# Layer 0's attention scores for two heads in three rounded passes, with Q's weight splits moved from VectorE to accumulating DMAs

## Chip, cores, metric

One core of a Trainium2 chip runs the whole program. The time is the device time of one execution in microseconds (us); the span is the time from the first to the last instruction in the profile of one execution.

## What is computed

An encoder trunk of two layers on x of 512 tokens by 1024 channels, float32. In each layer h is x after an RMS norm, scaled and shifted by values that come from the condition c; one projection h @ w_in feeds three groups of heads, whose outputs are joined and go through w_out; then a gated feed-forward block (2816 wide). What matters here is the attention group: four heads, two components of 64 channels each.

```python
q = apply_rope(rms_norm(q, q_g), cos, sin) * (QK_HEAD_DIM ** -0.5)
k = apply_rope(rms_norm(k, k_g), cos, sin)
s = jnp.einsum("bqhcd,bkhcd->bhcqk", qb, k)      # per head h and component c
p = jax.nn.softmax(s, axis=-1)
w = p[:, :, 0] - lam * p[:, :, 1]
o = jnp.einsum("bhqk,bkhe->bqhe", w, v)
```

The other two groups are a 31-tap depthwise convolution of a gated input (its taps run on VectorE, 62 instructions a layer) and a short gated convolution of three taps.

## The kernel before

Weights stream from HBM in units of 128 x 1024 (512 KB), numbered in the order of use; layer 0 has units 0 to 7 for the convolution's input (even) and K (odd), 8 to 11 for Q (`U_Q`), 12 to 15 for V (`U_V`), 16 to 21 for the short gate (`U_B`), then w_out, gate and up, down. SyncE loads a unit into one of two raw buffers (lines 428 to 453). ScalarE copies it to a rounded high half (`split_hi`, L581). The low half is made in one of two ways. For most units VectorE subtracts the high half from the raw data (`split_lo`, L880). For the units in `BY_DMA` ScalarE writes minus the raw data, rounded, into the low buffer (L583), and POOL issues a DMA that adds the unit from HBM to it (`add_raw`, L468 to L471). A product then takes three rounded passes: high by high, low by high, high by low (L1369 to L1371, L1430 to L1432). TensorE waits for a unit's low half in `weights_split` (L1359): on VectorE's semaphore or on that of the adding DMA. Both halves have four slots, and ScalarE's `step(u)` waits until unit u is used before it splits unit u + 4. SyncE's load of unit u + 2 waits for whoever read unit u's raw buffer last: VectorE, or ScalarE's negative copy.

Every engine follows an order written out by hand. In layer 0's mixer, which the change is about:

- ScalarE (L770 to L798): the gate's sigmoids and a table load ahead of `step(6)`, `step(7)`, then K's squares (L633), K's reciprocal root, `step` for units 8 to 11, Q's squares, its root, `step` for V's units with the copies of V, the copies of K transposed (L650) and of Q transposed (L654).
- VectorE (L1190 to L1270): the splits of the units ahead; at `s == 7` K's sums of squares (L1029), a Newton step and K's rotation (L1059 to L1073) over `s` 7 to 9; convolution taps where `TAPS_UNIT[0]` puts them, `{9: 4, 10: 6, 13: 2, 14: 7, 15: 6}`; lambda's products at `s == 10`; Q's sums at `s == 11` and Q's rotation over `s` 11 to 13. In layer 1 it then makes the low halves of K and Q transposed (`k_low` L1075, `q_low` L1081), four each. Then a loop over 16 tiles (head by block of 128 queries): row maximum (L1090), reciprocal of the row sums (L1097), the mix of the two components (L1105), and taps by `TAPS_TILE`.
- TensorE (L1505 to L1650): Q's and V's units, K's transposes (L1519) inside V's last unit, Q's transposes (L1531), the short gate in parts of six products (`b_part`), the scores (`scores(it)`). Layer 0 does the scores as full float32 products of 64 rows (L1577), layer 1 in three rounded passes (L1571). Ahead of the loop layer 0's order is `queries_t, b_part(0), scores(0), scores(1), b_part(1..3)`, and layer 1's `b_part(0), b_part(1), queries_t, b_part(2), scores(0), b_part(3), scores(1)`.
- POOL (L511 to L542): loads of modulation rows (`ada_load`), `rope_tables(0)` (L500), four more `ada_load`, the adds for units 12 to 19, then the attention's small factors and further adds and loads.

`ps` is PSUM, eight banks of 512 columns. The mixer's buffers lie over those of the feed-forward block.

Of the kernel before, what the change touches and what calls it, by code (L numbers as in the profile page):

```python
# [7 lines left out]
F32 = mybir.dt.float32  # L8
# [6 lines left out]
P = 128  # L15
# [41 lines left out]

DMA_FIRST, DMA_END = U_V, U_OUT + RING
DMA_MORE = (U_OUT + 6, U_GU + 2)
BY_DMA = (*range(DMA_FIRST, DMA_END), *range(*DMA_MORE), *range(UNITS + DMA_FIRST, UNITS + DMA_END))  # L60


def lo_by_dma(u):
# [42 lines left out]
R_Q, R_K, R_L = 0, DQ, 2 * DQ  # L106
N_ROW = 6 * DQ

PROBS = 3
N_TILES = HEADS * NT  # L110
N_TAPS = CC * TAPS_A
N_SHORT = CC * (TAPS_B + 1)


TAPS_UNIT = ({9: 4, 10: 6, 13: 2, 14: 7, 15: 6}, {3: 4, 4: 6, 5: 6, 6: 6, 9: 4, 10: 6})
TAPS_TILE = ((4, 4, 4, 3, 1, 4, 4, 3, 2, 4, 4, 0, 0, 0, 0, 0), (4, 3, 4, 3, 2, 4, 4, 3, 2, 1, 0, 0, 0, 0, 0, 0))


# [42 lines left out]
def encoder_kernel(nc, x_in, c_in, pos_in, freq_in, pcol_in, rows_in, ada_in, w_in, out):  # L161
    ctx = ExitStack()
    with ctx:
        top = [nc.sbuf_base]

        def place(name, shape, dt=F32, at=None):

            size = 4 * int(np.prod(shape[1:]))
            size += -size % 32
            if at is None:  # L170
                at = top[0]
                top[0] += size
            return nc.alloc_sbuf_tensor_at(name, shape, dt, offset=at), at + size

        def sb(name, shape, dt=F32):
            return place(name, shape, dt)[0]
# [14 lines left out]
        raw = sb("raw", [P, RAW, UE])  # L191
        w_hi = sb("w_hi", [P, RING, UE], F32R)
        w_lo = sb("w_lo", [P, RING, UE], F32R)
        rstd = sb("rstd", [P, 2, T])
        wa = sb("work_a", [P, 2, T])
        wb = sb("work_b", [P, 2, T])
        sq_base = top[0]
        sq_sum = sb("sq_sum", [P, T])
        c_b = sb("c_b", [P, D])
        tabs = sb("tabs", [P, 4, NT, DQ])  # L200
        trig = sb("trig", [P, 3, NT, HALF])
        ident = sb("ident", [P, P])
# [49 lines left out]
        c_row, _ = place("c_row", [1, D], at=spare_base)  # L252
        q_lo, k_lo_at = place("q_t_lo", [P, HEADS, T], F32R, at=spare_base)
        k_lo, _ = place("k_t_lo", [P, HEADS, T], F32R, at=k_lo_at)
        lam_prod, at = place("lam_prod", [P, 2 * L, DQ], at=at)
        assert at <= gu_end, "the mixer's buffers fit gu"

# [162 lines left out]
        @block.sync  # L420
        def _(sp):
            sp.dma_start(c_row[:], c_in).then_inc(s_c, 16)
            sp.dma_start(pos_i[:], pos_in).then_inc(s_pos, 16)
            sp.dma_start(freq[:], freq_in.partition_broadcast(P)).then_inc(s_fr, 16)
            for i in range(KC // 2):
                sp.dma_start(xT[:, 2 * i:2 * i + 2, :], x_in[:, 2 * i:2 * i + 2, :]).then_inc(s_x[i], 16)
            sp.dma_start(pcol[:], pcol_in).then_inc(s_pc, 16)
            for j in range(RAW):
                if j == 1:
                    ada_landed(sp, 0)  # L430
                sp.dma_start(raw[:, j, :], w_in[j]).then_inc(s_raw[j], 16)
            begin = RAW
            for l in range(L):

                end = UNITS * l + DMA_FIRST
                if begin < end:
                    made = lo_by_vector(begin - 1) - begin
                    with sp.Fori(begin // RAW, end // RAW) as i:
                        for j in range(RAW):
                            sp.wait_ge(s_wlo, RAW * i + (j - RAW + 1 + made))  # L440
                            sp.dma_start(raw[:, j, :], w_in[RAW * i + j]).then_inc(s_raw[j], 16)
                begin = (UNITS * l + DMA_END if l else DMA_MORE[1]) + RAW
                for u in range(end, begin):
                    if lo_by_dma(u - RAW):
                        sp.wait_ge(s_nhi, dma_units(u - RAW))
                    else:
                        sp.wait_ge(s_wlo, lo_by_vector(u - RAW))
                    sp.dma_start(raw[:, u % RAW, :], w_in[u]).then_inc(s_raw[u % RAW], 16)
            made = lo_by_vector(begin - 1) - begin
            with sp.Fori(begin // RAW, L * UNITS // RAW) as i:  # L450
                for j in range(RAW):
                    sp.wait_ge(s_wlo, RAW * i + (j - RAW + 1 + made))
                    sp.dma_start(raw[:, j, :], w_in[RAW * i + j]).then_inc(s_raw[j], 16)
            for n in range(KC):

                sp.wait_ge(s_xnew, 2 * KC * (L - 1) + KC + n + 1)
                sp.dma_start(out[n], xT[:, n, :]).then_inc(s_store, 16)
            sp.wait_ge(s_store, 16 * KC)
# [3 lines left out]
        def _(pool):  # L462
# [70 lines left out]
            pool.wait_ge(s_trig, 3)  # L533
            rope_tables(0)

            pool.wait_ge(s_acc, M_MID)
            for m in range(M_MID, M_MID + 4):
                ada_load(m)
# [38 lines left out]
        def _(act):  # L577
# [69 lines left out]

            def copy_k_t(l, h):
                act.wait_ge(s_ktr, HEADS * l + h + 1)
                act.activation((k_r if l else k_t)[:, h, :], ps[:, h, :], ACT.Copy).then_inc(s_kt, 1)  # L650

            def copy_q_t(l, h):
                act.wait_ge(s_qtr, HEADS * l + h + 1)
                act.activation((q_r if l else q_t)[:, h, :], ps[:, h, :], ACT.Copy).then_inc(s_qt, 1)  # L654

            def exps(l, it):
                I = N_TILES * l + it
# [216 lines left out]
        def _(dve):  # L874
# [197 lines left out]
                dve.wait_ge(s_rot, 2 * E + 2)  # L1072
                dve.tensor_tensor(qk[:, X, t], ta[:, e % 2], tb[:, e % 2], ALU.add).then_inc(s_rope, 1)  # L1073

            def k_low(h):  # L1075

                dve.wait_ge(s_kt, HEADS + h + 1)
                dve.tensor_tensor(k_lo[:, h, :], ps[:, h, :], k_r[:, h, :].bitcast(F32),
                                  ALU.subtract).then_inc(s_klo, 1)

            def q_low(h):  # L1081

                dve.wait_ge(s_qt, HEADS + h + 1)
                dve.tensor_tensor(q_lo[:, h, :], ps[:, h, :], q_r[:, h, :].bitcast(F32),
                                  ALU.subtract).then_inc(s_qlo, 1)

            def row_max(l, it):
# [79 lines left out]
            for l in range(L):  # L1167
# [66 lines left out]
                                              ALU.mult).then_inc(s_lam, 1)  # L1234
                        dve.wait_ge(s_lam, 2 * L)

                if l:
                    for h in range(HEADS):
                        k_low(h)
                    for h in range(HEADS):  # L1240
                        q_low(h)
                row_max(l, 0)
                row_inverse(l, 0)
                for it in range(N_TILES):
# [113 lines left out]
        def _(pe):  # L1358
# [117 lines left out]
            for l in range(L):  # L1476
# [46 lines left out]
                def queries_t():  # L1523

                    pe.wait_ge(s_rope, 2 * NT * (l + 1))
                    for hd in range(HEADS):
                        pe.wait_ge(s_kt, HEADS * l + hd + 1)
                        if l:
                            pe.wait_ge(s_klo, hd + 1)
                        for tt in range(NT):  # L1530
                            tr = pe.transpose(ps[:, hd, tt * P:(tt + 1) * P], qk[:, 1, tt, hd * P:(hd + 1) * P],  # L1531
                                              ident[:])
                        tr.then_inc(s_qtr, 1)
# [20 lines left out]
                def scores(it):  # L1554
                    hd, qt = divmod(it, NT)
                    if it < 2:

                        pe.wait_ge(s_qt, HEADS * l + 2 * it + 2)
                        pe.wait_ge(s_kt, HEADS * (l + 1))
                        if l:  # L1560
                            pe.wait_ge(s_klo, HEADS)
                            pe.wait_ge(s_qlo, 2 * it + 2)
                    else:

                        pe.wait_ge(s_exp, 2 * (N_TILES * l + it - 1))
                    if l:
                        cols = slice(qt * P, (qt + 1) * P)
                        for i, (q, k) in enumerate(((q_r, k_r), (q_lo, k_r), (q_r, k_lo))):
                            for comp in range(2):
                                r = slice(DQ * comp, DQ * (comp + 1))  # L1570
                                mm = pe.matmul(ps[:, 2 * (it % 2) + comp, :], q[r, hd, cols], k[r, hd, :],  # L1571
                                               start=i == 0, stop=i == 2)
                        mm.then_inc(s_scores, 1)
                        return
                    for comp in range(2):
                        r = slice(DQ * comp, DQ * (comp + 1))
                        mm = pe.matmul(ps[:, 2 * (it % 2) + comp, :], q_t[r, hd, qt * P:(qt + 1) * P],  # L1577
                                       k_t[r, hd, :], start=True, stop=True)
                    mm.then_inc(s_scores, 1)
# [28 lines left out]
                    units_by_chunk([U + U_OUT + s for s in range(3)], B_OUT, CHUNKS, s_yhi, s_y, KC * l,  # L1608
                                   range(b0, b1))

                if l == 0:
                    queries_t()
                    b_part(0)
                    scores(0)
                    scores(1)
                    for i in range(1, 4):
                        b_part(i)
                else:
                    b_part(0)
                    b_part(1)  # L1620
                    queries_t()
                    b_part(2)
                    scores(0)
                    b_part(3)
                    scores(1)
                for it in range(N_TILES):
                    if 0 < it < 2 * N_B - 1:
                        b_part(2 * it + 2)
# [135 lines left out]
```

## Time and profile before

| | |
|---|---|
| three runs | 1218.41, 1219.93, 1221.58 us; median 1219.93 |
| profiled execution | 1218.52 us, span 1216.7 us |
| mean granted TensorE clock | 0.992 |
| TensorE matmul busy | 97% of the span |
| VectorE, ScalarE, POOL busy | 58%, 41%, 10% |
| HBM read | 172.52 MB |

The profile has one execution. Busy shares are of the span; a timeline line gives an instruction's start, its duration, engine, source line and operands; a chain line gives what the end of the execution waited for at that time. PE is TensorE, DVE is VectorE, ACT is ScalarE, SP is SyncE.

### The profile page before, as it was taken

What the parts mean: (1) busy time and instruction counts of PE and PEld (TensorE: products, weight loads), DVE (VectorE), ACT (ScalarE), POOL (GpSimd) and SP (SyncE); (2) the same over time, 40 slices, a digit from 0 to 9 for tenths busy, and PEclk for the clock granted to TensorE, in tenths of its full rate; (3) what the DMA queues carried; (4) which work ended last, traced back from release to release, by engine and by line L of the source; (5) the groups of instructions that cost most, each with busy time, mean ns of one, the idle gap of its engine ahead of it and who ended that gap; (6) DMA issues with size and microseconds to landing.
All of it is one profiled execution on the core that took longest, in us unless ns stands there. A gap on an engine that the chain in (4) does not pass through costs nothing.

```text
span 1216.7 us, 14288 instructions
## 1 busy us (share of the span) xinstructions
PE 1182.3 (97%) x5130; PEld 928.9 (76%) x5130; DVE 707.8 (58%) x1020; ACT 492.9 (41%) x730; POOL 123.8 (10%) x195
## 2 busy tenths in 40 slices
PE   8999999889999999999989999999999999999998
PEld 6787555668888888888868876567888888888887
DVE  7989988876556433466666969746533333333321
ACT  4555778443232322322242557873423232322220
POOL 2411322211002000111000113100000000000000
PEclk9999999889999999999999999999999999999999
DMA  8787445957565232677413664313223223233332
GB/s 307 246 233 167 89 85 175 332 168 230 187 203 185 92 103 88 261 256 244 143 62 116 156 143 102 73 35 123 86 87 103 97 93 103 86 103 104 104 103 86
DMA packets 48939, 175.17 MB, mean 144 GB/s; under 512 B 5697, under 2 KB 5825, under 8 KB 48898
## 3 DMA queue, kind: packets, MB, share of 16 engines
q1 hardware_dynamic: 30386, 107.13, 26.6%
q0 software_dynamic: 18512, 67.51, 19.9%
q8 instruction: 23, 0.38, 0.1%
q14 instruction: 18, 0.15, 0.0%
HBM read 172.52 MB, written 2.10 MB: 144 GB/s over the span
## 4 chain that ended last, share of the span: by engine, by line
PE 81%; DVE 10%; ACT 5%; issue 2%; DMA 2%; SPq 0%; DVEq 0%; ACTq 0%
PE ps L1369 21%; PE ps L1371 21%; PE ps L1370 21%; PE ps L1399 3%; PE ps L1430 2%; PE ps L1432 2%; PE ps L1431 2%; DVE uc L997 2%; ACT prob L663 2%; DVE neg_max L1090 1%; PE ps L1602 1%; PE ps L1403 1%; PE ps L1415 1%; PE ps L1416 1%; PE ps L1420 1%
## 5 line engine op out<-in xcount | busy, mean ns | idle before, releaser
L581 ACT ACTIVATE w_hi<-raw 128x1024 fp32r<-128x1024 f32 x196 | 207.6, 1060 | 567.0 <-PE ps L1371 485.0
L880 DVE TENSOR_TENSOR w_lo<-raw,w_hi 128x1024 fp32r<-128x1024 f32 x164 | 201.2, 1227 | 263.6 <-ACT w_hi L581 263.4
L1369 PE MATMUL ps<-h_hi,w_hi 128*128 128x512 f32 x848 | 335.8, 396 | 5.7 <-DMA w_lo<-w_stream 5.7
L1371 PE MATMUL ps<-h_lo,w_hi 128*128 128x512 f32 x848 | 331.4, 391 | 0.0
L1370 PE MATMUL ps<-h_hi,w_lo 128*128 128x512 f32 x848 | 331.2, 391 | 0.0
L1369 PEld LDWEIGHTS ps<-h_hi,w_hi 128*128 128x128 f32 x848 | 159.8, 188 | 51.1 <-issue 12.8
L1371 PEld LDWEIGHTS ps<-h_lo,w_hi 128*128 128x128 f32 x848 | 159.7, 188 | 33.7
L1370 PEld LDWEIGHTS ps<-h_hi,w_lo 128*128 128x128 f32 x848 | 159.9, 189 | 31.8
L1369 PE MATMUL ps<-gu_hi,w_hi 128*128 128x512 f32 x352 | 136.9, 389 | 0.0
L1370 PE MATMUL ps<-gu_hi,w_lo 128*128 128x512 f32 x352 | 136.9, 389 | 0.0
L1371 PE MATMUL ps<-gu_lo,w_hi 128*128 128x512 f32 x352 | 136.9, 389 | 0.0
L1317 DVE TENSOR_TENSOR work_b<-ps,work_a 128x512 f32<-128x512 f32 x44 | 30.4, 691 | 115.7 <-PE ps L1371 92.3
L997 DVE SCALAR_TENSOR_TENSOR uc<-ua,pcol,uc 128x512 f32<-128x512 f32 x120 | 83.3, 743 | 0.0
L1369 PEld LDWEIGHTS ps<-gu_hi,w_hi 128*128 128x128 f32 x352 | 66.1, 188 | 13.8
L1370 PEld LDWEIGHTS ps<-gu_hi,w_lo 128*128 128x128 f32 x352 | 66.1, 188 | 13.7
L1371 PEld LDWEIGHTS ps<-gu_lo,w_hi 128*128 128x128 f32 x352 | 66.1, 188 | 13.7
L1430 PE MATMUL ps<-w_hi,h_hi 128*128 128x512 f32 x192 | 75.1, 391 | 0.2 <-DVE w_lo L880 0.2
L1432 PE MATMUL ps<-w_hi,h_lo 128*128 128x512 f32 x192 | 74.7, 389 | 0.0
L1431 PE MATMUL ps<-w_lo,h_hi 128*128 128x512 f32 x192 | 74.7, 389 | 0.0
L663 ACT ACTIVATE prob<-ps,neg_max 128x512 f32<-128x512 f32 x64 | 43.4, 684 | 31.1 <-DVE neg_max L1090 31.1
L1151 DVE SCALAR_TENSOR_TENSOR xT<-ps,mod,xT 128x512 f32<-128x512 f32 x32 | 24.0, 750 | 50.3 <-PE ps L1371 47.9
L471 POOL DMA_DIRECT2D w_lo<-w_stream x32 | 28.1, 879 | 185.8 <-ACT w_lo L583 185.8
(183 smaller groups left out, 1342.9 us busy)
## 6 DMA issues: line engine op xcount, KB each, us to landing
raw<-w_stream SPq DMA_DIRECT2D x196, 512.0 KB, 3.3
w_lo<-w_stream POOLq DMA_DIRECT2D x32, 512.0 KB, 7.8
ada_ring_gu<-ada POOLq DMA_DIRECT2D x28, 512.0 KB, 4.1
ada_ring_late<-ada POOLq DMA_DIRECT2D x28, 512.0 KB, 4.7
ada_ring_first<-ada POOLq DMA_DIRECT2D x16, 512.0 KB, 5.6
ada_ring_mid_a<-ada POOLq DMA_DIRECT2D x12, 512.0 KB, 8.2
ada_ring_mid_b<-ada POOLq DMA_DIRECT2D x12, 512.0 KB, 8.6
xT<-x_t SPq DMA_DIRECT2D x4, 512.0 KB, 5.7
```

What stands on the lines that cost most here:

```text
L581: act.activation(w_hi[:, u % RING, :], raw[:, u % RAW, :], ACT.Copy).then_inc(s_whi, 1)
L663: act.activation(prob[:, it % PROBS, comp, :], ps[:, 2 * (it % 2) + comp, :], ACT.Exp, bias=neg_max[:, it, comp:comp + 1], accum_out=row_s ...
L880: dve.tensor_tensor(w_lo[:, u % RING, :], raw[:, u % RAW, :], w_hi[:, u % RING, :].bitcast(F32), ALU.subtract).then_inc(s_wlo, 1)
L997: dve.scalar_tensor_tensor(uc[:, c, :], ua[:, c, j:j + T], w, uc[:, c, :], ALU.mult, ALU.add).then_inc(s_tap, 1)
L1317: dve.tensor_tensor(wb[:, f, :], ps[:, j, :], wa[:, f, :], ALU.mult).then_inc(s_pr, 1)
L1369: pe.matmul(dst, whi, rhs[0][:, n, :], start=start, stop=False)
L1370: pe.matmul(dst, wlo, rhs[0][:, n, :], start=False, stop=False)
L1371: return pe.matmul(dst, whi, rhs[1][:, n, :], start=False, stop=stop)
L1399: pe.matmul(ps[:, bank, :], wp[:, u % RING, n * P:(n + 1) * P], h_hi[:, n, :], start=b == 0 and wp is w_hi, stop=False)
L1430: pe.matmul(ps[:, bank, :], hs[0], ws[0], start=n == 0, stop=False)
L1431: pe.matmul(ps[:, bank, :], hs[0], ws[1], start=False, stop=False)
L1432: return pe.matmul(ps[:, bank, :], hs[1], ws[0], start=False, stop=n == KC - 1)
```

## The change

Layer 0's heads 0 and 1 take the three rounded passes; heads 2 and 3 stay in float32. Their low halves lie over the rope tables and over the norm's root buffer. Q's four units of layer 0 join those whose low half is made by DMA. Taps: four more before Q's sums, the six after the last V unit gone, three between K's and Q's low halves. TensorE's order ahead of the loop becomes layer 1's.

```diff
-BY_DMA = (*range(DMA_FIRST, DMA_END), *range(*DMA_MORE), *range(UNITS + DMA_FIRST, UNITS + DMA_END))
+BY_DMA = (*range(U_Q, DMA_END), *range(*DMA_MORE), *range(UNITS + DMA_FIRST, UNITS + DMA_END))
...
+HEADS_IN_PARTS = (2, HEADS)
+LOWS_BEFORE = (0, HEADS_IN_PARTS[0])
...
-TAPS_UNIT = ({9: 4, 10: 6, 13: 2, 14: 7, 15: 6}, {3: 4, 4: 6, 5: 6, 6: 6, 9: 4, 10: 6})
+TAPS_BETWEEN = 3
+TAPS_UNIT = ({9: 6, 10: 8, 13: 3, 14: 5}, {3: 4, 4: 6, 5: 6, 6: 6, 9: 4, 10: 6})
...
+        q_lo0, _ = place("q_t_lo_first", [P, HEADS_IN_PARTS[0], T], F32R, at=tabs_base)
+        k_lo0, _ = place("k_t_lo_first", [P, HEADS_IN_PARTS[0], T], F32R, at=rstd_base)
...
-                end = UNITS * l + DMA_FIRST
+                end = UNITS * l + (DMA_FIRST if l else U_Q)
...
             rope_tables(0)
 
+            for u in range(U_Q, U_V):
+                add_raw(u)
             pool.wait_ge(s_acc, M_MID)
             for m in range(M_MID, M_MID + 4):
                 ada_load(m)
...
-                act.activation((k_r if l else k_t)[:, h, :], ps[:, h, :], ACT.Copy).then_inc(s_kt, 1)
+                act.activation((k_r if h < HEADS_IN_PARTS[l] else k_t)[:, h, :], ps[:, h, :], ACT.Copy).then_inc(s_kt, 1)
...
-                if l:
-                    for h in range(HEADS):
-                        k_low(h)
-                    for h in range(HEADS):
-                        q_low(h)
+                for h in range(HEADS_IN_PARTS[l]):
+                    k_low(l, h)
+                if l == 0:
+                    conv_a_taps(l, TAPS_BETWEEN)
+                for h in range(HEADS_IN_PARTS[l]):
+                    q_low(l, h)
                 row_max(l, 0)
...
                         pe.wait_ge(s_kt, HEADS * l + hd + 1)
-                        if l:
-                            pe.wait_ge(s_klo, hd + 1)
+                        if hd < HEADS_IN_PARTS[l]:
+                            pe.wait_ge(s_klo, LOWS_BEFORE[l] + hd + 1)
...
-                        if l:
-                            pe.wait_ge(s_klo, HEADS)
-                            pe.wait_ge(s_qlo, 2 * it + 2)
+                        lows = HEADS_IN_PARTS[l]
+                        pe.wait_ge(s_klo, LOWS_BEFORE[l] + lows)
+                        pe.wait_ge(s_qlo, LOWS_BEFORE[l] + min(2 * it + 2, lows))
...
-                    if l:
+                    if hd < HEADS_IN_PARTS[l]:
                         cols = slice(qt * P, (qt + 1) * P)
-                        for i, (q, k) in enumerate(((q_r, k_r), (q_lo, k_r), (q_r, k_lo))):
+                        ql, kl = (q_lo, k_lo) if l else (q_lo0, k_lo0)
+                        for i, (q, k) in enumerate(((q_r, k_r), (ql, k_r), (q_r, kl))):
...
-                if l == 0:
-                    queries_t()
-                    b_part(0)
-                    scores(0)
-                    scores(1)
-                    for i in range(1, 4):
-                        b_part(i)
-                else:
-                    b_part(0)
-                    b_part(1)
-                    queries_t()
-                    b_part(2)
-                    scores(0)
-                    b_part(3)
-                    scores(1)
+                b_part(0)
+                b_part(1)
+                queries_t()
+                b_part(2)
+                scores(0)
+                b_part(3)
+                scores(1)
```

## Rows read from the trace of the kernel before

**Rows 1.** The page's first part: busy time, share of the span, instructions.
```profile
PE 1182.3 (97%) x5130; PEld 928.9 (76%) x5130; DVE 707.8 (58%) x1020; ACT 492.9 (41%) x730; POOL 123.8 (10%) x195
```
**Rows 2.** Windows of layer 0's attention: length, busy PE, PEld, DVE, ACT, POOL, clock, DMA.
```profile
130.00:140.00 10.00, 9.60 (x44) 5.81 (x42) 9.55 (x16) 7.46 (x16) 3.17 (x4) 1.00 0.55 117
...
150.00:160.00 10.00, 10.00 (x44) 6.19 (x42) 9.75 (x16) 7.46 (x17) 3.42 (x3) 1.00 0.55 130
```
**Rows 3.** The chain that ended last, layer 0 ahead of the attention: start, us, what.
```profile
65.93 2.36 DVE w_lo L880 x2
68.29 2.39 DVE qk_ss L1029 x4
...
84.51 5.29 DVE uc L997 x8
...
90.98 2.39 DVE qk_ss L1029 x4
...
103.37 0.69 DVE tn L1059
...
106.25 5.36 DVE uc L997 x9
...
116.58 1.15 DVE neg_max L1090
```
**Rows 4.** TensorE's timeline: scores in layer 0 and layer 1, layer 1's end of V.
```profile
143.28 1.13 PE L1577 MATMUL ps<-k_t,q_t 64*128 64x512 f32 x4
144.34 0.50 PE L1369 MATMUL ps<-h_hi,w_hi 128*128 128x512 f32 x1
...
715.18 0.39 PE L1369 MATMUL ps<-h_hi,w_hi 128*128 128x512 f32 x1
...
748.92 0.51 PE L1571 MATMUL ps<-k_t_hi,q_t_hi 64*128 64x512 f32 x2
...
749.82 0.50 PE L1369 MATMUL ps<-h_hi,w_hi 128*128 128x512 f32 x1
```
**Rows 5.** VectorE's timeline in layer 1: low halves of Q, first row maximum.
```profile
719.17 2.48 DVE L1084 TENSOR_TENSOR q_t_lo<-ps,q_t_hi 128x512 fp32r<-128x512 f32 x4 [4.68 <-ACT q_t_hi L654]
722.16 1.22 DVE L1090 TENSOR_REDUCE neg_max<-ps 128x2 f32<-128x1024 f32 x1 [0.50 <-PE ps L1571]
```
**Rows 6.** TensorE's timeline in layer 0: Q's first product, K's transposes, Q's transposes.
```profile
64.86 0.39 PE L1430 MATMUL ps<-w_hi,h_hi 128*128 128x512 f32 x1
...
105.66 1.91 PE L1519 MATMUL ps<-ident,qk 128*128 128x128 f32 x16
...
110.16 1.91 PE L1531 MATMUL ps<-ident,qk 128*128 128x128 f32 x16
```
**Rows 7.** The low halves of the weights from 55 to 130 us: ns min/median/max, landings.
```profile
L583 ACT ACTIVATE w_lo<-raw x9: 1042/1044/1065, 72.9 to 128.1; 128x1024 fp32r<-128x1024 f32 x9
...
DMA to landing us min/median/max: 7.6/7.9/8.6
```
**Rows 8.** ScalarE's timeline: splits of units 10 and 11, K's first squares.
```profile
64.74 2.01 ACT L581 ACTIVATE w_hi<-raw 128x1024 fp32r<-128x1024 f32 x2
66.65 1.06 ACT L633 ACTIVATE work_a<-ps 128x512 f32<-128x512 f32 x2
```
**Rows 9.** POOL's timeline: its first instruction after the rope tables.
```profile
60.36 2.17 POOL L466 DMA_DIRECT2D ada_ring_mid_a<-ada  x4
```
**Rows 10.** Line 471, the 32 adding DMAs of the whole run.
```profile
DMA to landing us min/median/max: 6.4/7.8/12.0
```
**Rows 11.** A window at the start of layer 1; columns as in rows 2.
```profile
624.00:628.00 4.00, 3.29 (x8) 2.67 (x9) 3.74 (x6) 2.28 (x4) 0.00 (x0) 0.57 0.34 129
```
**Rows 12.** TensorE's timeline: first products after two long waits, in brackets.
```profile
237.00 0.79 PE L1369 MATMUL ps<-h_hi,w_hi 128*128 128x512 f32 x1 [5.66 <-DMA w_lo<-w_stream]
...
624.71 0.77 PE L1415 MATMUL ps<-h_hi,w_hi 128*128 128x512 f32 x1 [3.18 <-ACT h_hi L619]
```

More of the change, by code:

```diff
@@ L193, in encoder_kernel @@
         w_lo = sb("w_lo", [P, RING, UE], F32R)
+        rstd_base = top[0]
         rstd = sb("rstd", [P, 2, T])
@@ L199, in encoder_kernel @@
         c_b = sb("c_b", [P, D])
+        tabs_base = top[0]
         tabs = sb("tabs", [P, 4, NT, DQ])
@@ L649, in copy_k_t @@
                 act.wait_ge(s_ktr, HEADS * l + h + 1)
-                act.activation((k_r if l else k_t)[:, h, :], ps[:, h, :], ACT.Copy).then_inc(s_kt, 1)
+                act.activation((k_r if h < HEADS_IN_PARTS[l] else k_t)[:, h, :], ps[:, h, :], ACT.Copy).then_inc(s_kt, 1)
             def copy_q_t(l, h):
                 act.wait_ge(s_qtr, HEADS * l + h + 1)
-                act.activation((q_r if l else q_t)[:, h, :], ps[:, h, :], ACT.Copy).then_inc(s_qt, 1)
+                act.activation((q_r if h < HEADS_IN_PARTS[l] else q_t)[:, h, :], ps[:, h, :], ACT.Copy).then_inc(s_qt, 1)
             def exps(l, it):
@@ L1073, in qk_rotate, with k_low, q_low @@
                 dve.tensor_tensor(qk[:, X, t], ta[:, e % 2], tb[:, e % 2], ALU.add).then_inc(s_rope, 1)
-            def k_low(h):
-                dve.wait_ge(s_kt, HEADS + h + 1)
-                dve.tensor_tensor(k_lo[:, h, :], ps[:, h, :], k_r[:, h, :].bitcast(F32),
+            def k_low(l, h):
+                dve.wait_ge(s_kt, HEADS * l + h + 1)
+                dve.tensor_tensor((k_lo if l else k_lo0)[:, h, :], ps[:, h, :], k_r[:, h, :].bitcast(F32),
                                   ALU.subtract).then_inc(s_klo, 1)
-            def q_low(h):
-                dve.wait_ge(s_qt, HEADS + h + 1)
-                dve.tensor_tensor(q_lo[:, h, :], ps[:, h, :], q_r[:, h, :].bitcast(F32),
+            def q_low(l, h):
+                dve.wait_ge(s_qt, HEADS * l + h + 1)
+                dve.tensor_tensor((q_lo if l else q_lo0)[:, h, :], ps[:, h, :], q_r[:, h, :].bitcast(F32),
                                   ALU.subtract).then_inc(s_qlo, 1)
```

## The prediction

> **What bounds the kernel now.** I read the page's busy shares first, then the slices of layer 0's mixer, then the chain that ended last in time, and last the timelines of the engines at its joints. TensorE is busy 97% of the span [rows 1]: what makes it wait or adds to its queue is the time. In the attention of layer 0 there are two regimes [rows 2]. In the slice at 130 us VectorE works 9.55 of 10 us and TensorE has 9.60; in the slice at 150 us TensorE has all 10 us, with VectorE close behind. The chain [rows 3] tells what decides when this stage starts: from 65.93 us to 116.58 us it is nearly all VectorE, with no gap: two splits of Q's weights, K's sums of squares, K's rotation, ten taps and the lambda work, Q's sums at 90.98, Q's rotation until 106.25, nine taps, six more, and only then the first row maximum at 116.58. TensorE meanwhile runs full on the Q and V units, so VectorE's queue up to this maximum is one runner and TensorE's queue up to the first scores is the other.
>
> **The scores.** A tile's scores in layer 0 start at 143.28 and the next product starts at 144.34: 1.06 us. Layer 1 has the three rounded passes already: 748.92 to 749.82, 0.90 us [rows 4]. So a tile gains 0.16 us, eight tiles 1.3 us of TensorE's time at most. The tiles are 0 to 7. Tiles 0 and 1 stand ahead of the loop, 2 to 6 are computed where VectorE sets the pace, and only tile 7 lies in the stretch where TensorE is full. I count 0.16 us for it, 0.1 for the rest: -0.2 us. A score pass runs no longer on ScalarE or VectorE, whose maximum and exponentials read the same banks.
>
> **The low halves of K and Q.** Four more subtractions on VectorE, ahead of the first maximum. Layer 1 does four of them in 2.48 us [rows 5], so four cost 2.5 us. The three taps between them and the other taps that move are only moved: 25 before the maximum in both kernels (22 in units and 3 between, against 25 in units). But four of them pass Q's sums and rotation, so these start 4 x 0.66 = 2.6 us later (0.66 from eight taps in 5.29 us, [rows 3]). They take nothing at the maximum; they matter if TensorE waits for Q's normalised values before K's transposes (the last of them starts at 103.37 [rows 3], the transposes at 105.66 [rows 6]: slack 1.6 us, less than the delay; but see the late weights).
>
> **Q's splits leave VectorE.** Four subtractions of 1.23 us go. Units 8 and 9 were split before VectorE waited for the gate anyway: worth nothing. Units 10 and 11 are the 2.36 us at 65.93 [rows 3]. But in their place ScalarE makes a negative copy per unit, 1.04 us each [rows 7], and its queue has both splits ahead of K's squares: splits at 64.74, squares at 66.65 [rows 8]. The squares move to 66.65 + 1.92 = 68.57, the first is there at 69.15, and VectorE, which started its sums at 68.29, starts 0.9 us later in spite of 2.4 us less work. The copies of units 8 and 9 lie in gaps of ScalarE.
>
> **VectorE's runner, summed.** Sums start +0.9; four subtractions +2.5; so the second low half of Q ends at 116.5 + 3.4 = 119.9 us. Now a step that was hidden: before, the scores of tile 0 were long there when VectorE came to the maximum; now they wait for Q's low halves. That adds their 0.9 us and some 0.15 us of hand-over: first maximum at 121.0 us, +4.5 us.
>
> **TensorE's runner.** Unit 8 of the weights is the first of Q, begun at 64.86 us with no pause after K's last product [rows 6]. Its low half is now an accumulating DMA from POOL. ScalarE's negative copy is ready by about 58 us, but POOL's queue has the rope tables ahead; its next instruction, now the first of four loads of modulation rows, starts at 60.36 us [rows 9], and the add takes that place. The nine adds of this stretch landed 7.6 to 8.6 us after issue [rows 7], all 32 of the run 6.4 to 12.0 with a median of 7.8 [rows 10]. So unit 8 is complete at 66.8 to 72.4, and I take 68.2, from the median and the nearest rows: TensorE stands still 3.3 us (bounds 1.9 and 7.5). Units 9, 10 and 11 are issued at about 61.3, 66.8 and 68.7 and needed at 73.6, 79.1 and 84.5: in time, with nothing to pay. The four modulation loads, 2 MB, start 9 us later at POOL; they are read after the attention, so nothing waits, though they now share the engines with unit 12's add, which has over 10 us to spare. SP's raw loads for units 10 to 13 wait for the negative copies instead of VectorE; these end within 0.5 us of the old subtractions, so I cost them at nothing; if they are late, ScalarE's split for unit 12 is what waits.
>
> By the fit of two microseconds plus size over 436 GB/s in the Trainium skill (DMA: Bandwidth & Descriptors, section "Anatomy of one DMA — SWDGE (gpsimd) path"), 512 KB would land in 3.2 us, at 63.6, and there would be no wait at all; by that price alone the result would be the second case below. Every accumulating transfer of this trace took at least twice that.
>
> A wait of this length has a second price. After TensorE waited 3.18 us at the start of layer 1 [rows 12], the slice of 4 us from there shows a granted clock of 0.57 [rows 11], that is a stretch at 1.2 GHz; after the 5.66 us wait for an accumulated half, products come at half speed too (0.79 us for the first record, where full clock shows 0.5 [rows 4, 12]). In the 624 us slice 43% of 4 us is missing, 1.7 us of product time. I take 1.6 us, with 0 as the lower bound (the wait may be shorter) and 2.8 as the upper.
>
> Q and V then end at 110.16 [rows 6] + 3.3 + 1.6 = 115.1 us. The new order of layer 0 (two parts of the short gate, Q's transposes, a part, scores) is layer 1's. There it took from the end of V at 715.18 to the first maximum at 722.16, 7.0 us [rows 4, 5], set by TensorE. So the first maximum comes at 122.1 us: +5.6 us against 116.5. This is later than VectorE's 121.0, so it decides. K's transposes, now at 110.6, no longer meet Q's normalising, which ends at about 107.6. The 3.3 us and the 4.5 us are not to be added: the runners are parallel.
>
> **After the first maximum.** VectorE's load per tile is unchanged and fills the slice, TensorE's is full from tile 4 on; neither can catch up, so the delay goes through. Sum: +5.6 - 0.2 = +5.4 us. On the profiled execution (span 1216.7, own time 1218.52) that is 1223.9; the median of the three runs, 1219.93, is 1.4 above it, so I forecast 1225.3 us. A measurement of this kernel tells about 0.3% (3.7 us) from no change; the forecast is 0.44%.
>
> **Rivals.** (a) VectorE leads: unit 8 lands sooner, or the clock doesn't fall. For it: the lower bound of 6.4 us gives a wait of 1.9 us. Then +4.5 - 0.2: 1224.2 us. The skill's shorter transfer ends here too. Chance 0.27. (b) Unit 8 lands near the upper bound (12.0 us): wait 7.5, V ends at 120 us, +10 us, 1230. Against it: rows 7. Chance 0.07. (c) Not slower: the delay is swallowed further on. TensorE waits 5.66 us at 237 us for an accumulated half [rows 12]. If those transfers were paced by something that does not move with the attention, up to 5.4 us would vanish there: about 1219.9. It decides if the loads of modulation rows at 187 us and later keep their places. Against it: POOL issues them only after the sixteenth tile's scores, and the unit's raw load follows VectorE's split in the same queue. Chance 0.12. (d) TensorE alone sets the stage, VectorE's chain being shadowed, and the transfer is early: then layer 1's order from V's end gives 110.16 + 7.0 = 117.1, +0.6, less the scores: 1220.3. It needs both runners wrong. Chance 0.06. Faster by over 0.3% would need more than all eight tiles' 1.3 us; no row gives it. I leave 0.03 for that.
>
> **The numbers.** The forecast has 0.45. Slower by over 0.3%: forecast, (b) and most of (a), 0.74. Within: (c), (d) and the rest of (a), 0.22. Faster 0.04. The range, 1221.5 to 1230.0: the lower end cuts off (c) and (d), the upper takes in transfers up to about 11 us. Within the slower cases alone 1223.5 to 1230.
>
> **What would show it.** A wait of TensorE for the accumulated half of unit 8 near 65 us, of about 3 us, with a granted clock below 1 behind it; K's sums on VectorE at about 69.2; Q's sums near 94.5; the first row maximum at 121 to 123 us; score triples of 0.90 us in tiles 0 to 7; the twelfth tile's scores 5 us later than before. I am wrong if TensorE runs through at 65 us and the maximum still comes before 119 us, or if the maximum is late but the wait at 237 us shrinks by as much.

## The result and the profile after

The changed kernel took 1224.03 us (median of 7 runs, 1221.8 to 1225.11) against 1218.96 for the kernel before in the same comparison: ratio 1.0037, 95% interval 1.0025 to 1.0049, that is 4.5 us slower (3.0 to 6.0). A second comparison gave 1.0045 (1.0032 to 1.0058). The profiled execution took 1224.03 us with a span of 1222.2, 5.5 us longer than before's span.

The chain that ended last, changed kernel, layer 0 ahead of the attention (start, us, what):

```profile
59.51 7.76 DMA raw<-w_stream
67.35 1.06 ACT w_hi L594
68.41 0.95 ACT w_lo L596
69.35 0.49 ACT work_a L646
69.97 2.48 DVE qk_ss L1042 x4
...
86.26 7.95 DVE uc L1010 x12
...
95.38 2.39 DVE qk_ss L1042 x4
...
110.65 4.05 DVE uc L1010 x7
...
116.25 1.29 DVE k_t_lo_first L1091 x2
117.54 1.98 DVE uc L1010 x3
119.52 1.21 DVE q_t_lo_first L1097 x2
120.87 0.99 PE ps L1586 x6
121.88 1.24 DVE neg_max L1103
```

Beside [rows 3]: K's sums start 1.7 us later (68.29 before), Q's 4.4 us later (90.98), and the first row maximum comes at 121.88 instead of 116.58. That is 5.3 us of the span's 5.5; behind it only tenths are gained or lost between these two profiles. The chain goes over VectorE, and its head is new: a raw load that took 7.76 us (unit 11's) and ScalarE's two copies of that unit stand ahead of the squares.

TensorE's timeline, changed kernel, at the joints of [rows 6] and at the scores:

```profile
67.10 0.76 PE L1444 MATMUL ps<-w_hi,h_hi 128*128 128x512 f32 x1 [2.27 <-DMA w_lo<-w_stream]
67.66 0.63 PE L1445 MATMUL ps<-w_lo,h_hi 128*128 128x512 f32 x1
...
109.66 1.91 PE L1533 MATMUL ps<-ident,qk 128*128 128x128 f32 x16
...
114.16 0.39 PE L1383 MATMUL ps<-h_hi,w_hi 128*128 128x512 f32 x1
...
117.09 2.10 PE L1545 MATMUL ps<-ident,qk 128*128 128x128 f32 x16
...
120.87 0.50 PE L1586 MATMUL ps<-k_t_hi,q_t_hi 64*128 64x512 f32 x2 [0.29 <-DVE q_t_lo_first L1097]
```

The window behind the wait, its columns as in [rows 2]:

```profile
68.00:72.00 4.00, 4.00 (x13) 3.11 (x12) 2.02 (x4) 3.30 (x6) 2.35 (x5) 0.68 0.72 201
```

TensorE waits for unit 8's low half, 2.27 us, and its first products behind the wait run at 1.2 GHz (0.43 us from start to start instead of 0.23; the granted clock of the window is 0.68). V ends at 114.16, where the short gate's first product (L1383) starts, 4.0 us later than before. But at 120.87 it is TensorE that waits, 0.29 us, for VectorE's low halves of Q. So both queues came almost together, VectorE last.

POOL's timeline, changed kernel, from the end of the rope tables:

```profile
57.33 0.88 POOL L519 TENSOR_TENSOR tabs<-trig,rows 128x128 f32<-128x128 f32 x2
58.15 0.89 POOL L482 DMA_DIRECT2D w_lo<-w_stream  x1
59.79 0.88 POOL L482 DMA_DIRECT2D w_lo<-w_stream  x1 [0.74 <-ACT w_lo L596]
```

The rope tables ended 2.2 us sooner than in [rows 9], so the add was issued at 58.15; it landed after 8.9 us, just ahead of the product at 67.10. A tile's scores take what was forecast. At tile 7 they take 1.06 us in float32 [rows 4] and 0.89 us in three passes, by the chain of the changed kernel:

```profile
148.75 0.89 PE ps L1586 x6
149.64 0.43 PE ps L1383
```

### The profile page after: what moved, and what is told of

It reads as the page before. It is cut to its first block, busy times and chain, and to the rows that moved or that the text cites. A ratio compares the mean times of both kernels' runs of the same rounds, so it can differ in the third digit from the quotient of the medians.

```text
span 1222.2 us, 14317 instructions
## 1 busy us (share of the span) xinstructions
PE 1183.5 (97%) x5146; PEld 931.8 (76%) x5146; DVE 705.5 (58%) x1020; ACT 496.8 (41%) x734; POOL 125.1 (10%) x199
## 4 chain that ended last, share of the span: by engine, by line
PE 79%; DVE 11%; ACT 6%; issue 2%; DMA 2%; ACTq 0%; DVEq 0%
PE ps L1383 21%; PE ps L1384 21%; PE ps L1385 21%; PE ps L1413 3%; DVE uc L1010 2%; PE ps L1445 2%; PE ps L1444 2%; PE ps L1446 2%; ACT prob L676 2%; DVE neg_max L1103 1%; PE ps L1617 1%; PE ps L1417 1%; DMA raw<-w_stream 1%; DVE ada_ring_first L946 1%; DVE w_lo L893 1%
## 5 line engine op out<-in xcount | busy, mean ns | idle before, releaser
L893 DVE TENSOR_TENSOR w_lo<-raw,w_hi 128x1024 fp32r<-128x1024 f32 x160 | 196.3, 1227 | 262.1 <-ACT w_hi L594 262.0
L1383 PE MATMUL ps<-h_hi,w_hi 128*128 128x512 f32 x848 | 335.9, 396 | 5.6 <-DMA w_lo<-w_stream 5.6
L1383 PEld LDWEIGHTS ps<-h_hi,w_hi 128*128 128x128 f32 x848 | 159.9, 189 | 48.5 <-issue 10.0
L1383 PE MATMUL ps<-gu_hi,w_hi 128*128 128x512 f32 x352 | 136.9, 389 | 0.0
L1383 PEld LDWEIGHTS ps<-gu_hi,w_hi 128*128 128x128 f32 x352 | 66.1, 188 | 13.6
L482 POOL DMA_DIRECT2D w_lo<-w_stream x36 | 31.6, 879 | 189.6 <-ACT w_lo L596 188.1
```

The costliest lines, as they stand in the source:

```text
L482: pool.dma_start(w_lo[:, u % RING, :], w_in[u], accum_op=ALU.add).then_inc(s_wadd[u % RING], 16)
L893: dve.tensor_tensor(w_lo[:, u % RING, :], raw[:, u % RAW, :], w_hi[:, u % RING, :].bitcast(F32), ALU.subtract).then_inc(s_wlo, 1)
L1383: pe.matmul(dst, whi, rhs[0][:, n, :], start=start, stop=False)
```

## The experiments

Theory A, at first, was the prediction's: TensorE's late unit 8 and VectorE's queue are parallel, and the later sets the end. Rival B: the transfers are hidden and help VectorE, the low halves alone cost the time. After the first four runs A became A2: VectorE's queue leads. Each time below is a ratio to the kernel before, run beside it, with its 95% interval, and the same in us. A profile shows one execution, and executions of one kernel differ by 1 to 7 us, so the times are compared by their medians and the profiles are read for the path only. "The first maximum" is VectorE's first row maximum of layer 0; before, it started at 116.49 us on VectorE's timeline.

**1. Q's splits back on VectorE.**

```diff
-BY_DMA = (*range(U_Q, DMA_END), ...
+BY_DMA = (*range(DMA_FIRST, DMA_END), ...
-            for u in range(U_Q, U_V):
-                add_raw(u)
```

SyncE's loop over the units split by VectorE ends at unit 12 again.

> The changed kernel with Q's four units split by VectorE again; scores, taps and order stay changed. Theory A (two queues run in parallel up to the first row maximum, TensorE's behind the late half of unit 8 and VectorE's behind ScalarE's negative copies and the raw load of unit 11, and the later of them sets the end): K's sums start at 68.3 us as before, Q's low halves end at about 119.0, the first row maximum comes at about 120.1 us instead of 121.9, TensorE has no wait at 65 us and no slow clock behind it; the time is 1.8 us below the changed kernel's, 3.4 us above the kernel before. Rival B (the transfers are hidden and take 2.4 us off VectorE, the extra low halves alone cost the time): the time is that of the changed kernel or up to 2.4 us above it.

Measured 1.0026 (1.0014 to 1.0039), +3.2 us. Close to A's 3.4 in time, but the profile is not A's (it is that of the slowest of ten executions, 1225.12 us). TensorE's and VectorE's timelines of this run:

```profile
108.92 3.23 PE L1531 MATMUL ps<-ident,qk 128*128 128x128 f32 x16 [3.36 <-DVE tn L1070]
```
```profile
70.29 1.27 DVE L1040 TENSOR_REDUCE qk_ss<-work_a 128x8 f32<-128x512 f32 x2
...
122.17 1.23 DVE L1101 TENSOR_REDUCE neg_max<-ps 128x2 f32<-128x1024 f32 x1 [1.14 <-PE ps L1584]
```

With no adding DMA for Q, K's sums still start at 70.3: unit 11's raw load landed in 7.8 us here too, beside POOL's four modulation loads, which this time began at 58.9 instead of 60.4. So a slow raw load needs only early traffic from POOL, of either kind. And without the wait at 65 us TensorE comes early to K's transposes and waits 3.36 us for Q's normalised values, which the late sums and the four moved taps delay, and comes out of it at a granted clock of 0.50. In the changed kernel the late unit covers this.

**2. Only the DMA splits, on the kernel before.** The edit is the reverse of the last one, made on the old kernel.

> The kernel before with Q's four units of layer 0 split by accumulating DMAs, nothing else. Theory A: TensorE waits 2 to 3.5 us near 65 us and runs at a granted clock of half for a stretch behind it, V ends near 114.2; K's sums start near 70.0; the first row maximum comes at 118.5 to 119.5 us instead of 116.5, and the time is 2 to 3 us above the kernel before. Rival B: the first maximum comes 1 to 2.4 us sooner than before and the time is at or below the kernel before.

Measured 1.001 (1.0002 to 1.0019), +1.2 us (0.2 to 2.3): the sign of A, half its size. TensorE's wait was 1.55 us with full clock behind it, K's sums started at 69.23, the first maximum came at 117.76. Against B, which had the time at or below that of before: 4.9 us less work on VectorE made nothing faster.

**3. No three-pass scores.**

```diff
-HEADS_IN_PARTS = (2, HEADS)
+HEADS_IN_PARTS = (0, HEADS)
```

All scores of layer 0 are plain float32; the waits for low halves go with them, and the two buffers keep their size.

> The changed kernel with all four heads of layer 0 in plain float32 and no low halves of K and Q; transfers, taps and order stay changed. Theory A: VectorE has 2.5 us less and is ready at about 118.2, but TensorE's queue from the end of V (114.2) still takes 7 us, so the first row maximum comes at about 121.3 us and the time is only 0 to 0.5 us below the changed kernel's. Rival B: the first maximum comes 2.5 to 3.4 us sooner, and the time falls by as much.

Measured 1.0026 (1.0016 to 1.0035), +3.2 us; first maximum at 120.31, 1.6 sooner than in the changed kernel, where A gave 0.6 and B 2.5 or more. TensorE's timeline shows why A was off:

```profile
67.14 0.50 PE L1444 MATMUL ps<-w_hi,h_hi 128*128 128x512 f32 x1 [2.30 <-DMA w_lo<-w_stream]
```

The wait is as long as the changed kernel's 2.27 us, yet the product behind it takes 0.50 us, not 0.76: the clock did not fall (granted 1.00 throughout). TensorE led this run: it started the scores at 119.13, and VectorE waited 1.94 us for them.

**4. Only the scores, on the kernel before.** Heads 0 and 1 in three passes with their low halves; splits, taps and order old.

> The kernel before with the three rounded passes for heads 0 and 1 of layer 0 and their low halves, nothing else (taps, order and splits as before). Theory A: VectorE's four subtractions put the last low half of Q at 119.0 us, the scores of tile 0 wait for it, the first row maximum comes at about 120.1 us, and the time is 3.4 us above the kernel before. Rival B says the same here. A third view (the shorter passes pay for the low halves): the time is within 0.5 us of the kernel before.

Measured 1.0068 (1.0053 to 1.0084), +8.3 us: more than twice every theory. TensorE's timeline:

```profile
117.54 3.65 PE L1543 MATMUL ps<-ident,qk 128*128 128x128 f32 x16 [7.00 <-DVE k_t_lo_first L1089]
...
122.52 0.50 PE L1584 MATMUL ps<-k_t_hi,q_t_hi 64*128 64x512 f32 x2
```

I had counted the four subtractions (2.5 us) as a sum on VectorE. They are a chain over three engines: Q's transposes overwrite the banks that K's low halves are read from, K's low halves stood behind 15 taps, and Q's copies, low halves and scores then follow one by one. The first maximum comes at 123.53, 7.0 us late. So the moved taps and the new order, which cost time without the scores (run 3 against run 2: +3.2 against +1.2), give back some 5 us with them (run 1 against this one: +3.2 against +8.3). Which of the two gives it is not shown; runs 7 and 8 undo one each, beside the DMA splits.

**5. The changed kernel again.** No edit.

> The changed kernel once more, beside the next three on one chip. Both theories: 4 to 5 us above the kernel before. If the wait for unit 8's low half near 65 us comes out at some 2.3 us again, it tells by this second profile whether the granted clock falls behind a wait of this length each time.

Measured 1.0045 (1.0032 to 1.0058), +5.5 us. TensorE's timeline:

```profile
67.45 0.50 PE L1444 MATMUL ps<-w_hi,h_hi 128*128 128x512 f32 x1 [2.06 <-DMA w_lo<-w_stream]
89.81 0.50 PE L1444 MATMUL ps<-w_hi,h_hi 128*128 128x512 f32 x1 [0.30 <-DMA w_lo<-w_stream]
...
117.44 2.10 PE L1545 MATMUL ps<-ident,qk 128*128 128x128 f32 x16 [1.08 <-DVE k_t_lo_first L1091]
```

No slow clock this time, so TensorE ends V at 113.48, 0.7 us sooner, and it only waits longer for VectorE, 1.08 us at Q's transposes: the first maximum is at 122.23, no sooner. It is 0.35 us later, as are K's sums (70.32 against 69.97). So VectorE leads the changed kernel here.

**6. Only units 10 and 11 by DMA** (`range(U_Q + 2, ...)` in both places).

> The changed kernel with units 8 and 9 split by VectorE and only 10 and 11 by accumulating DMAs. Theory A2 (VectorE's queue, behind ScalarE's negative copies and the raw load of unit 11, leads to the first row maximum; TensorE's wait for unit 8 lies beside it): no wait of TensorE near 65 us, K's sums still at 69 to 70.3 us, TensorE waits 2 to 3.4 us at K's transposes instead, the first row maximum stays at 121 to 122.2 us, and the time is that of the changed kernel within 1 us. Theory A1 (the late half of unit 8 leads): the first maximum comes 1 to 2 us sooner and the time falls by as much.

Measured 1.0044 (1.0031 to 1.0057), +5.4 us. The time is the one that A2 gave, but the run does not test A2, because TensorE led it by another late unit. TensorE's timeline and the adds issued from 72 to 80 us in this run:

```profile
90.90 0.80 PE L1444 MATMUL ps<-w_hi,h_hi 128*128 128x512 f32 x1 [3.64 <-DMA w_lo<-w_stream]
```
```profile
DMA to landing us min/median/max: 15.4/15.9/16.4
```

V's first unit, 12, is late by 3.64 us: its add was queued behind the four modulation loads that the change had put off, and took 16.4 us (unit 13's 15.4). Behind the wait the granted clock is 0.50. VectorE waited 2.43 us for the copies of Q transposed and 1.68 us for the scores, and the first maximum comes at 124.17.

**7. TensorE's old order** in the changed kernel: `queries_t()`, `b_part(0)`, `scores(0)`, `scores(1)`, then the three other parts.

> The changed kernel with TensorE's order ahead of the loop as before (Q's transposes first, then one part, two scores, three parts). Theory A2: Q's transposes stand before K's low halves are read out of the banks and wait 2 to 3 us from V's end; the low halves of Q are VectorE's, so the first row maximum stays within 1 us of the changed kernel's, the parts behind the scores make TensorE about 1 us late at the first tile, and the time is 0 to 1.5 us above the changed kernel's. Rival (the order costs TensorE nothing): no such wait and the same time.

Measured 1.0037 (1.0025 to 1.005), +4.5 us; first maximum at 122.17. The wait is there, 3.77 us for K's low halves at Q's transposes, with a granted clock of 0.50 behind it, and it is not free: VectorE waits 2.28 us for the scores, and the first maximum stands 53.0 us behind K's sums instead of run 5's 51.9. K's sums started 1.2 us sooner than in run 5 (69.14), which hides this 1.1 us in the profile. By the time, run 7 can't be told from run 5.

**8. The old places of the taps** in the changed kernel.

```diff
-TAPS_BETWEEN = 3
-TAPS_UNIT = ({9: 6, 10: 8, 13: 3, 14: 5}, ...
+TAPS_BETWEEN = 0
+TAPS_UNIT = ({9: 4, 10: 6, 13: 2, 14: 7, 15: 6}, ...
```

> The changed kernel with the taps where they were (10, 2, 7, 6 and none between K's and Q's low halves). Theory A2: K's low halves come behind fifteen taps at about 118.3 us, Q's transposes wait for them about 2 us, Q's low halves and the scores follow in series, the first row maximum comes near 123.8 us, and the time is 1.5 to 2.5 us above the changed kernel's. Rival (the place of the taps is free, since their number up to the maximum is the same): the same time within 0.5 us.

Measured 1.0052 (1.0039 to 1.0064), +6.3 us; Q's transposes wait 3.06 us for K's low halves, first maximum at 122.92. K's sums started at 69.19 here, so the maximum stands 53.7 us behind them, 1.8 us more than in run 5, as A2 had it. The times differ by only 0.8 us, less than A2's 1.5 to 2.5, and their intervals overlap: by the times it is not settled.

**9. K's squares first, on the kernel before.** ScalarE squares K, and VectorE sums it, ahead of the splits of units 10 and 11.

```diff
                         act.preload_act_table_set("natural_log_exp_and_others")
+                        if l == 0:
+                            act.wait_ge(s_unit, U + N_AK)
+                            qk_square(l, 0)
                     step(U + s)
...
                         conv_input(l)
+                        if l == 0:
+                            qk_sums(l, 0)
                     split_lo(U + s + RING)
...
```

At their old places both calls stay for layer 1 alone.

> The kernel before with K's squares on ScalarE and K's sums on VectorE ahead of the splits of units 10 and 11. Theory A2 (VectorE's queue from K's sums on leads to the first row maximum, in the kernel before too): the sums start near 65.5 us instead of 68.3, the Newton step near 70 instead of 71.3, the first row maximum comes at 115.0 to 115.5 instead of 116.5 (TensorE's queue stands at 115.0), and the time is 1.0 to 1.4 us below the kernel before. Rival (the stage's start does not carry to the end): the first maximum comes sooner, the time does not move.

Measured 0.9981 (0.997 to 0.9992), 2.3 us faster than the kernel before. VectorE's timeline:

```profile
65.89 1.28 DVE L1033 TENSOR_REDUCE qk_ss<-work_a 128x8 f32<-128x512 f32 x2 [1.53 <-ACT work_a L633]
...
70.54 0.18 DVE L1041 TENSOR_TENSOR newton<-qk_rs 128x32 f32<-128x32 f32 x1
...
115.67 1.21 DVE L1094 TENSOR_REDUCE neg_max<-ps 128x2 f32<-128x1024 f32 x1
```

The sums start 2.3 us sooner and the maximum 0.8 us sooner than in the profile of before. The time gained 1.0 to 3.7 us by its interval, more than the 0.8 us of the maximum; what gives the rest is not shown. The rival, by which the time does not move, falls.

**10. The same, with the modulation loads later.**

```diff
-            pool.wait_ge(s_acc, M_MID)
-            for m in range(M_MID, M_MID + 4):
-                ada_load(m)
             for u in range(U_V, U_B + RING):
                 add_raw(u)
+            pool.wait_ge(s_acc, M_MID)
+            for m in range(M_MID, M_MID + 4):
+                ada_load(m)
```

> The same, and POOL's four loads of modulation rows stand behind the adds for V and the first four units of the short gate. Theory A2: unit 11's raw load lands in 3 to 5 us in every execution, ScalarE's split of it no longer waits; first maximum and time as in the run before or up to 0.5 us lower. Rival (the loads are now late where they are read): VectorE waits for them near 197 us and the time is above the run before.

Measured 0.9985 (0.9975 to 0.9996), -1.8 us: the same as run 9. Landings of the raw loads issued from 58 to 64 us, in run 9 and in run 10:

```profile
DMA to landing us min/median/max: 3.2/5.4/7.5
```
```profile
DMA to landing us min/median/max: 3.2/3.3/3.4
```

The raw load is quick once POOL's traffic is gone, and it buys nothing here, since ScalarE's splits stand behind the squares. VectorE had no wait for the loads near 197 us, so they were in time.

**11. The later loads alone, in the changed kernel.** The edit of run 10.

> The changed kernel with POOL's four loads of modulation rows behind the adds for V and the first four units of the short gate. Theory A2: the add for unit 12 lands in 8 us instead of 12 or more and TensorE's short wait at V's first unit (0.3 us in one profile of the changed kernel) is gone; unit 11's raw load is no faster, since the adds for units 8 and 9 slow it by themselves (7 us and more), so K's sums stay at 69 to 70.3 us, the first maximum at 121 to 122.3 us and the time within 0.7 us of the changed kernel's. Rival (the modulation loads are what slows the raw load): K's sums come at 69.1 or sooner and the time falls by 1 us.

Measured 1.0036 (1.0023 to 1.0049), +4.4 us. ScalarE still waited 0.49 us for unit 11's raw load, K's sums were at 70.9, the first maximum at 122.81. The add for unit 12, in the changed kernel and in this run:

```profile
DMA to landing us min/median/max: 10.8/10.8/10.8
```
```profile
DMA to landing us min/median/max: 8.0/8.0/8.0
```

The sums and the maximum are 0.5 us later than A2 stated, but the transfer is mended and the time is not, as A2 had it; the rival falls.

**12. All mends in the changed kernel**: only units 10 and 11 by DMA, the loads later, K's squares and root ahead of the splits.

> The changed kernel with all three mends: units 8 and 9 split by VectorE again, the modulation loads behind V's adds, K's squares and reciprocal root ahead of ScalarE's splits of units 10 and 11. Theory A2: no wait of TensorE at 65 us nor at 87 us, the Newton step at 69 to 70 us, V ends at 110 to 111 us, the low halves of K and Q still stand on VectorE, and the first row maximum comes at 118 to 119 us: the time is 1.5 to 2.5 us above the kernel before, 2 to 3 us below the changed kernel's. Rival (the extra low halves cost nothing once the transfers are mended): the time is at or below the kernel before.

Measured 1.0015 (1.0006 to 1.0024), +1.8 us (0.7 to 2.9): the time is A2's. But the first maximum is at 120.79, not 118 to 119. VectorE and TensorE:

```profile
69.49 0.19 DVE L1056 TENSOR_TENSOR newton<-qk_rs 128x32 f32<-128x32 f32 x1 [1.26 <-ACT qk_rs L652]
```
```profile
77.67 0.50 PE L1450 MATMUL ps<-w_hi,h_hi 128*128 128x512 f32 x1 [1.80 <-DMA w_lo<-w_stream]
```

ScalarE reaches unit 10 later, its add is issued at 69.29, and TensorE waits 1.80 us for it and then has some 3.4 us at a granted clock of 0.50, from 78.4 us on. VectorE was ahead: its first low half of Q waited 0.56 us for ScalarE's copy, and it waited 1.68 us for the scores. The rival, by which the low halves cost nothing once the transfers are mended, is not decided: a transfer was late again, and TensorE led. The best version is therefore run 9, which has no three-pass scores; it beats the kernel before by 2.3 us and, by difference, the changed kernel by some 7.

## Why the prediction was right, and where its steps were not

The forecast was +5.4 us; 4.5 (3.0 to 6.0) and 5.5 (3.9 to 7.1) were measured. The view that mattered, two queues up to the first row maximum and nothing behind it that absorbs a delay, held: the maximum moved 5.4 us and the span 5.5. That the number fits so well is in part luck: the forecast had the other queue last, put TensorE's wait 1.0 us too long and VectorE's start 0.8 us too early.

The profiles that have both the new order and the new places of the taps tell who leads. Times are us from the span's start:

| profile | K's sums | V's end | maximum | from K's sums | from V's end |
|---|---|---|---|---|---|
| changed kernel | 69.97 | 114.16 | 121.88 | 51.91 | 7.72 |
| run 5 | 70.32 | 113.48 | 122.23 | 51.91 | 8.75 |
| run 11 | 70.93 | 114.09 | 122.81 | 51.88 | 8.72 |
| run 1 | 70.29 | 115.10 | 122.17 | 51.88 | 7.07 |
| run 3 | 70.02 | 113.17 | 120.31 | 50.29 | 7.14 |
| run 6 | 69.22 | 117.22 | 124.17 | 54.95 | 6.95 |
| run 12 | 65.77 | 113.84 | 120.79 | 55.02 | 6.95 |

In the first four the maximum keeps its distance from K's sums, whatever V's end does: VectorE leads. In the last three it keeps the distance of about 7.0 us from V's end that the prediction took from layer 1: TensorE leads. In run 1 both arrive together.

- **The scores**: 0.16 us a tile is confirmed by the row at 148.75. That only one tile makes use of it is not shown; the profiles differ by as much behind the maximum.
- **Which queue decides** failed. The prediction took TensorE's, at 122.1, over VectorE's, at 121.0. VectorE's came at 121.9, while TensorE's alone would have given 121.1 (V's end at 114.16 and 7.0 us). Runs 5 and 11 showed it again. Rival (a) had this leader, at a lower price.
- **VectorE's start** was the mis-sized term: +0.9 us for ScalarE's negative copies, +1.7 measured. I had costed SP's raw loads at nothing, "if they are late, ScalarE's split for unit 12 is what waits"; it was unit 11's split, which waited 0.81 us and stood ahead of the squares (0.58 us in run 5). In runs 2, 7 and 8 it did not wait, and K's sums started at 69.1 to 69.2, as forecast. Run 1 showed the same load as slow with Q's splits on VectorE, when POOL is early.
- **The late unit 8**: 3.3 us forecast, 2.27 and 2.06 measured (1.40 to 2.30 over all runs that have it). The add was issued 1.4 to 2.2 us sooner than the one profile I read let expect, and landed after 8.9 and 8.5 us instead of 7.8. By the fit in the Trainium skill (DMA: Bandwidth & Descriptors, "Anatomy of one DMA — SWDGE (gpsimd) path") the estimate would have been 3.2 us. The quickest add of all runs here took 5.4 us; the measurement decides.
- **The clock behind the wait** fell in the first profile and cost 1.7 us there (1.6 forecast), but nothing in the second.
- **Unit 12 "has over 10 us to spare"** failed: behind the modulation loads its add took 10.8 us and 14.2 us, and TensorE waited 0.30 us in the second profile; 3.64 in run 6.
- **The low halves as a sum of 2.5 us** held only because the change moved the taps too. VectorE's way from K's sums to the maximum grew by 3.6 us, the 2.5 and the 1.05 for the scores that now wait. Alone they cost 8.3 us (run 4), a chain over three engines that my working did not have.
- **Nothing absorbs it later** held: TensorE's wait near 237 us was 5.66 us before and 5.55 after, and ended 5.0 us later, so rival (c) falls. In the profiles of all runs the end of this wait moved as far as the first maximum did, to within 1.2 us.

What stays open: how much of the 4.5 us is the DMA splits'. Alone they cost 1.2 us (0.2 to 2.3), and in the changed kernel taking them out gained 1.3 us by the two ratios, with intervals that overlap. Nor do the runs show what the low halves cost once no transfer is late.

## What to carry to other kernels

Where two engines' queues run side by side to a common point, work out both, and both again without each late transfer: a wait that is removed can uncover another as long (runs 1 and 6). When two queues arrive within a microsecond of each other, as here, expect either to lead. Work taken off a loaded engine gains nothing if what replaces it stands ahead of that engine's next input; moving the input ahead of the work (run 9) gained more than moving the work. Count a low half, a bank and a copy as a chain over engines, not as a sum on one.

## What was not expected of the hardware

- The length of TensorE's wait alone doesn't tell whether the clock falls: 1.80, 2.27, 3.36 and 3.64 us (runs 12, the first profile after, 1, 6) were followed by a stretch at 1.2 GHz (granted clock 0.50), 2.06, 2.30 and 3.06 us (runs 5, 3, 8) were not (1.00). The waits of 3.77 and 7.00 us (runs 7, 4) were, those of 1.40 to 1.97 us for unit 8 (runs 7, 8, 2, 11) were not. The Trainium skill (TensorE: Matmul & The Clock Gate, "Part 1: The HAM clock gate (the "warmup" mystery)") tells the like of a kernel's start, where one kernel measured 6, 11 or 14 slow products. The traces here show the spread behind a wait.
- Unit 11's raw load of 512 KB, issued at 59.5 to 60.8 us, landed in 3.4 to 4.3 us where POOL had no transfer beside it (runs 10, 6, 12), and in 6.9 to 7.8 us where POOL's transfers, adding or plain, began at 58.1 to 59.4 us.
- Eight small products of POOL (the rope tables) ended at 58.2 to 60.6 us in different executions. With Q's splits on VectorE, POOL's loads followed at 58.9, 59.2, 60.4 and 60.6 us (runs 1 and 9, before, run 4), and unit 11's raw load took 7.8, 7.5, 5.1 and 4.5 us. That the start of the loads is the cause is argued from this order; run 10, with no loads there, agrees.
